# Two-layer streaming encoder with a top-2 mixture of 16 experts: rows gathered and results scattered by each item, in token order

**Profiler page.** The page is one execution under the profiler, slowest core; times in us unless marked ns, Lnnn a source line. Parts: engine busy times, 40 slices in busy tenths (PEclk is TensorE's granted clock), DMA queues, the critical chain, the costliest instruction groups (busy, mean ns, idle before and its releaser), DMA issues. The chain is left out here.

```text
span 1796.0 us, 22567 instructions
## 1 busy us (share of the span) xinstructions
PE 1472.0 (82%) x7931; PEld 1156.5 (64%) x7939; DVE 956.8 (53%) x1311; ACT 870.9 (48%) x1522; POOL 413.4 (23%) x296
## 2 busy tenths in 40 slices
PE   3399999997835999999816999999886189999980
PEld 0387777765624888878615877777565178787860
DVE  0545442214273887877646433443335469777755
ACT  2233334445033787877614333433322258777853
POOL 1200111110133344334342000000012324343323
PEclk8699999999966999999956999999988589999985
DMA  8855553132044999999751334442243269999954
GB/s 279 344 179 194 176 174 101 66 142 83 11 168 190 377 403 394 404 388 404 290 191 47 96 101 125 141 132 72 72 152 141 111 259 410 396 384 399 391 213 172
DMA packets 153295, 393.97 MB, mean 219 GB/s; under 512 B 14708, under 2 KB 76916, under 8 KB 127108
## 3 DMA queue, kind: packets, MB, share of 16 engines
q1 hardware_dynamic: 145672, 368.65, 55.4%
q0 software_dynamic: 7552, 24.39, 3.7%
HBM read 341.87 MB, written 51.12 MB: 219 GB/s over the span
## 5 line engine op out<-in xcount | busy, mean ns | idle before, releaser
L597 PE MATMUL bank<-ring_r,arena_r 128*128 128x512 f32 x816 | 322.8, 396 | 0.0
L596 PE MATMUL bank<-ring_r,hT_r 128*128 128x384 f32 x640 | 238.7, 373 | 4.3 <-DVE ring_r L651 4.3
L598 PE MATMUL bank<-ring_r,work_r 128*128 128x384 f32 x640 | 216.5, 338 | 0.0
L597 PE MATMUL bank<-ring_r,hT_r 128*128 128x384 f32 x640 | 216.4, 338 | 0.0
L1839 DVE TENSOR_TENSOR ring_r<-ring,arena_r 128x1024 fp32r<-128x1024 f32 x102 | 143.1, 1429 | 64.8 <-ACT arena_r L1833 64.6
L597 PEld LDWEIGHTS bank<-ring_r,arena_r 128*128 128x128 f32 x816 | 156.5, 192 | 31.5
L1839 DVE TENSOR_TENSOR ring_r<-ring,work_r 128x1024 fp32r<-128x1024 f32 x102 | 152.1, 1516 | 26.2 <-ACT work_r L1833 26.2
L1833 ACT ACTIVATE hT_r<-ring 128x1024 fp32r<-128x1024 f32 x136 | 136.2, 1054 | 60.0 <-DMA ring<-in_w_gate 60.0
L1833 ACT ACTIVATE arena_r<-ring 128x1024 fp32r<-128x1024 f32 x136 | 135.8, 1051 | 41.2 <-DMA ring<-in_w_down 40.9
L1839 DVE TENSOR_TENSOR ring_r<-ring,hT_r 128x1024 fp32r<-128x1024 f32 x102 | 128.7, 1289 | 47.5 <-ACT hT_r L1833 46.2
L596 PEld LDWEIGHTS bank<-ring_r,hT_r 128*128 128x128 f32 x640 | 121.1, 189 | 45.5 <-issue 43.5
(11 more groups left out here) (333 smaller groups left out, 2901.6 us busy)
## 6 DMA issues: line engine op xcount, KB each, us to landing
ring<-in_w_gate SPq DMA_DIRECT2D x68, 1024.0 KB, 7.6
ring<-in_w_up SPq DMA_DIRECT2D x68, 1024.0 KB, 7.8
ring<-in_w_down SPq DMA_DIRECT2D x68, 1024.0 KB, 8.0
bc<-in_w_ada SPq DMA_DIRECT2D x40, 1024.0 KB, 6.9
arena<-slot_rows SPq DMA_DIRECT2D x34, 512.0 KB, 9.3
slot_rows<-arena SPq DMA_DIRECT2D x34, 512.0 KB, 9.8
slot_rows<-arena SPq DMA_DIRECT2D x1, 12800.0 KB, 41.1
bc<-in_w_in_even SPq DMA_DIRECT2D x64, 192.0 KB, 3.2
```

The costliest lines, as they stand in the source:

```text
L596: nc.tensor.matmul(acc, rows_hi, w_hi, start=first, stop=False)
L597: nc.tensor.matmul(acc, rows_hi, w_lo, start=False, stop=False)
L598: return nc.tensor.matmul(acc, rows_lo, w_hi, start=False, stop=last)
```

**Starting point.**

| what | value |
|---|---|
| time, median of 3 runs | 1803.03 us (1801.99 to 1809.63) |
| the profiled execution: its own time | 1797.81 us |
| its span | 1796.0 us |
| busy: PE, DVE, ACT, POOL | 82%, 53%, 48%, 23% of the span |
| mean DMA rate over the span | 219 GB/s |
| 700 to 740 us (items of layer 0): PE busy, granted clock | 39.89 of 40 us, 1.00 |
| 700 to 740 us: mean busy share of the DMA engines, rate | 1.01, 397 GB/s |
| zeroing of slot_rows: one DMA of 12,800 KB | 41.1 us from issue to landing |
| rows in, rows out: 34 DMAs each of 512 KB | 9.3 and 9.8 us from issue to landing |
| indirect DMAs, 20 into and 20 out of slot_rows | GpSimd's median 962 and 953 ns each |

**Computes.**

```python
def _moe(h, w_router, b_router, w_gate, w_up, w_down):
    B, T, D = h.shape
    t = h.reshape(B * T, D)
    s = jax.nn.sigmoid((t @ w_router).astype(jnp.float32))
    sel = s + b_router.astype(jnp.float32)
    grp_score = lax.top_k(sel.reshape(-1, N_GROUPS, EXPERTS_PER_GROUP), TOP_K)[0].sum(-1)
    grp = jnp.argmax(grp_score, axis=-1)
    in_grp = (jnp.arange(N_EXPERTS) // EXPERTS_PER_GROUP)[None, :] == grp[:, None]
    _, idx = lax.top_k(jnp.where(in_grp, sel, -jnp.inf), TOP_K)
    w = jnp.take_along_axis(s, idx, axis=-1)
    w = w / jnp.sum(w, axis=-1, keepdims=True)
    gates = jnp.sum(jax.nn.one_hot(idx, N_EXPERTS, dtype=jnp.float32) * w[..., None], axis=1)
    a = jax.nn.silu(jnp.einsum('nd,edf->nef', t, w_gate)) * jnp.einsum('nd,edf->nef', t, w_up)
    a = a * gates[:, :, None].astype(a.dtype)
    return jnp.einsum('nef,efd->nd', a, w_down).reshape(B, T, D)
...
        h = _rmsnorm(x, wts['norm_ffn'][l]) * (1.0 + sc2) + sh2
        x = x + g2 * _moe(h, wts['w_router'], wts['b_router'], wts['w_gate'][l], wts['w_up'][l], wts['w_down'][l])
```

**Modification.** The route phase now inverts the slot table on the chip: VectorE turns each token's slots into one-hot rows, ten matmuls on TensorE bring row number and gate to their slot, and VectorE writes two index tables (slot_tok: which token row a slot reads; slot_out: which row of the result it writes; unused slots get an index out of bounds, which the DMA leaves out) and slot_gate. The normed rows are stored plainly into moe_in (544 rows). Each item gathers its valid rows from there and scatters its valid results into moe_out (2 x 544 rows, in token order), both as one indirect DMA on GpSimd between its low-part splits. ScalarE applies the gate as it takes the results out of PSUM. In combine SyncE loads both result rows of a tile with plain DMAs, and the gating on ScalarE is gone. slot_rows, its zeroing and the ten scatters and ten gathers of each layer are gone.

```diff
@@ -102,7 +102,8 @@
             return r32(ap).bitcast(F32)
-        slot_rows = nc.dram_tensor("slot_rows", (SLOTS, D), F32, kind="Internal").ap()
+        moe_in = nc.dram_tensor("moe_in", (TOK, D), F32, kind="Internal").ap()
+        moe_out = nc.dram_tensor("moe_out", (2 * TOK, D), F32, kind="Internal").ap()
         mod_rows = nc.dram_tensor("mod_rows", (2, 2, 6 * D), F32, kind="Internal").ap()
...
@@ -540,8 +545,6 @@
         def norm_pool(pool, name):
             s, o = NORM, NORM_NO[name]
-            if name == "norm_mix0":
-                pool.memset(zeros, 0.0).then_inc(g["zero_rows"], 1)
             if name.startswith("norm_mix"):
                 for flat in (hT_flat, hT2_flat):
                     pool.tensor_copy(r32(flat[:, KD * TOK:HT_LEN]), ones[:, 0:P - DEC])
...
@@ -759,9 +761,6 @@
                 elif c < 16:
                     ada_bias(sp, 1, c, c - 12)
-            sp.wait_ge(g["zero_rows"], 1)
-            sp.dma_start(slot_rows.rearrange("(n p) d -> p n d", p=P),
-                         zeros.unsqueeze(1).to_broadcast([P, MAX_ITEMS, D])).then_inc(g["zeroed"], 16)
             sp.wait_ge(g["phase"], PH["norm_mix0"])
             fuse_load(sp, 0, 1)
             chunk_load(ada_chunk(0, 0))
@@ -1061,8 +1060,6 @@
                 r, n = rows(t), nkeys(t)
                 if u >= 2:
                     act.wait_ge(DF["pt"], u - 1)
-                else:
-                    act.wait_ge(g["zeroed"], 16)
                 for c in range(2):
                     o = 8 * (u % 2) + c
                     act.wait_ge(DF["m"], 2 * u + c + 1)
...
@@ -1844,6 +1840,16 @@
         rt = arena[:, 5120:9216]
         e_rows = rt[0:NE, 3200:3200 + TOK]
+        rt2 = arena[:, 10240:14336]
+        slot_hot = rt2[:, 0:1280].rearrange("p (n s) -> p n s", s=P)
+        item_ge = rt2[:, 1280:1540].rearrange("p (n i) -> p n i", i=MAX_ITEMS + 1)
+        item_hot = rt2[:, 1540:1790].rearrange("p (n i) -> p n i", i=MAX_ITEMS)
+        item_val = rt2[:, 1790:2290].rearrange("p (n i) -> p n i", i=2 * MAX_ITEMS)
+        row_no, item_0, slot_no = rt2[:, 2290:2300], rt2[:, 2300:2326], rt2[:, 2326:2454]
+        slot_of, slot_in, items_below = rt2[:, 2454:2464], rt2[:, 2464:2474], rt2[:, 2474:2484]
+        row_of, unused, second = rt2[:, 2484:2509], rt2[:, 2509:2534], rt2[:, 2534:2559]
+        assert MAX_ITEMS == 25
+
         def rv(i, n=TILES * NE):
             return rt[:, 96 * i:96 * i + n]
@@ -1862,6 +1868,13 @@
                 last = nc.tensor.matmul(bank[1][:, NE * (e + 1):NE * (TILES + 1)].rearrange("p (t e) -> p t e", e=NE),
                                         ones_b[:, :], m, start=False, stop=e == TILES - 1, skip_group_check=True)
             last.then_inc(s["pos"], 1)
+            for c in range(2):
+                pe.wait_ge(s[("near", "far")[c]], l + 1)
+                for t in range(TILES):
+                    r, ct = rows(t), TILES * c + t
+                    last = nc.tensor.matmul(bank[2][:, 0:2 * MAX_ITEMS], slot_hot[0:r, ct, :], item_val[0:r, ct, :],
+                                            start=ct == 0, stop=ct == 2 * TILES - 1)
+            last.then_inc(s["map"], 1)
             phase_end("pe", pe)
         def route_act(act, l):
@@ -1885,19 +1898,34 @@
                       allow_small_or_imprecise_dtypes=True)
             pool.iota(rt[:, 2960:3040], pattern=[[0, NE], [P, TILES]], base=0, channel_multiplier=0,
                       allow_small_or_imprecise_dtypes=True)
+            pool.iota(row_no.rearrange("p (c t) -> p c t", c=2), pattern=[[TOK, 2], [P, TILES]], base=1, channel_multiplier=1,
+                      allow_small_or_imprecise_dtypes=True)
+            pool.iota(item_0, pattern=[[P, MAX_ITEMS + 1]], base=0, channel_multiplier=0, allow_small_or_imprecise_dtypes=True)
+            pool.iota(slot_no, pattern=[[1, P]], base=0, channel_multiplier=0, allow_small_or_imprecise_dtypes=True)
             pool.memset(mask_b[:, :], 0.0)
             pool.drain()
             pool.memset(rt[:, 2960:2961], -1.0)
             pool.memset(rv(1), 1.0).then_inc(s["cnt"], 1)
-            pool.wait_ge(s["done"], l + 1)
-
-            for t in range(TILES):
-                r = rows(t)
-                for c in range(2):
-                    pool.indirect_dma_start(slot_rows, bass.IndirectOffsetOnAxis(ids[0:r, c, t:t + 1], 0),
-                                            h_rows[0:r, t, :], None).then_inc(s["scat"], 16)
-            pool.wait_ge(s["scat"], 16 * 2 * TILES * (l + 1))
+            pool.wait_ge(s["h"], 32 * (l + 1))
+            pool.wait_ge(s["slots"], l + 1)
+            item_rows_in(pool, layer_first(pool, l), 0)
             phase_end("pool", pool)
+
+        def item_rows_in(pool, n, i):
+
+            pool.tensor_copy(now_tok[:, :], slot_tok[:, bass.ds(i, 1)]).then_inc(MO["now_tok"], 1)
+            pool.wait_ge(MO["now_tok"], n + 1)
+            settle(pool)
+            pool.indirect_dma_start(m_x, None, moe_in, bass.IndirectOffsetOnAxis(now_tok[:, :], 0),
+                                    bounds_check=TOK - 1, oob_is_err=False).then_inc(MO["x"], 16)
+
+        def item_rows_out(pool, n, i):
+
+            pool.tensor_copy(now_out[:, :], slot_out[:, bass.ds(i, 1)]).then_inc(MO["now_out"], 1)
+            pool.wait_ge(MO["now_out"], n + 1)
+            settle(pool)
+            pool.indirect_dma_start(moe_out, bass.IndirectOffsetOnAxis(now_out[:, :], 0), m_y, None,
+                                    bounds_check=2 * TOK - 1, oob_is_err=False).then_inc(MO["y"], 16)
         def route_dve(dve, l):
             s = RT
@@ -1975,9 +2003,28 @@
             lk.do(dve.tensor_tensor(T3(dst, NE), T3(dst, NE), bt(st, NE), ALU.add))
             for c, oh in enumerate((oh1, oh2)):
                 lk.do(dve.tensor_tensor(tmp, dst, oh, ALU.mult))
-                lk.do(dve.tensor_reduce(m1, T3(tmp, NE), X, ALU.add))
-                lk.do(dve.tensor_copy(ids[:, c, :], m1))
-            dve.drain().then_inc(s["done"], 1)
+                lk.do(dve.tensor_reduce(slot_of[:, TILES * c:TILES * (c + 1)], T3(tmp, NE), X, ALU.add))
+            n = 2 * TILES
+            wide = lambda v, k: v.unsqueeze(2).to_broadcast([P, n, k])
+            lk.do(dve.tensor_tensor(item_ge, wide(slot_of, MAX_ITEMS + 1), item_0.unsqueeze(1).to_broadcast([P, n, MAX_ITEMS + 1]), ALU.is_ge))
+            lk.step(dve.tensor_reduce(items_below, item_ge[:, :, 1:MAX_ITEMS + 1], X, ALU.add))
+            lk.do(dve.tensor_tensor(item_hot, item_ge[:, :, 0:MAX_ITEMS], item_ge[:, :, 1:MAX_ITEMS + 1], ALU.subtract))
+            lk.step(dve.scalar_tensor_tensor(out=slot_in, in0=items_below, scalar=-float(P), in1=slot_of, op0=ALU.mult, op1=ALU.add))
+            lk.step(dve.tensor_tensor(item_val[:, :, 0:MAX_ITEMS], item_hot, wide(row_no, MAX_ITEMS), ALU.mult))
+            lk.do(dve.tensor_tensor(item_val[:, :, MAX_ITEMS:2 * MAX_ITEMS], item_hot,
+                                    wide(gates[:, :, :].rearrange("p c t -> p (c t)"), MAX_ITEMS), ALU.mult))
+            for c in range(2):
+                ct = slice(TILES * c, TILES * (c + 1))
+                dve.tensor_tensor(slot_hot[:, ct, :], bt(slot_no, P), be(slot_in[:, ct], P), ALU.is_equal).then_inc(s[("near", "far")[c]], 1)
+            dve.wait_ge(s["map"], l + 1)
+            lk.step(dve.tensor_copy(slot_gate[:, :], bank[2][:, MAX_ITEMS:2 * MAX_ITEMS]))
+            lk.do(dve.tensor_scalar(row_of, bank[2][:, 0:MAX_ITEMS], -1.0, None, ALU.add))
+            lk.step(dve.tensor_scalar(unused, row_of, 0.0, 4.0 * TOK, ALU.is_lt, ALU.mult))
+            lk.do(dve.tensor_scalar(second, row_of, float(TOK), -float(TOK), ALU.is_ge, ALU.mult))
+            lk.do(dve.tensor_tensor(row_of, row_of, unused, ALU.add))
+            lk.step(dve.tensor_copy(slot_out[:, :], row_of))
+            lk.do(dve.scalar_tensor_tensor(out=slot_tok[:, :], in0=second, scalar=1.0, in1=row_of, op0=ALU.mult, op1=ALU.add))
+            dve.drain().then_inc(s["slots"], 1)
             grid = rt[0:1, 2560:2560 + MAX_ITEMS * NE].rearrange("p (n e) -> p n e", e=NE)
             lk.do(dve.tensor_tensor(grid, item[0:1, :].unsqueeze(2).to_broadcast([1, MAX_ITEMS, NE]),
@@ -2015,56 +2062,44 @@
             sp.wait_ge(g["phase"], PH[f"out{l}"])
             for c in "gud":
                 load(c, 0)
+            o = NORM_NO[f"norm_ffn{l}"]
+            sp.wait_ge(NORM["shifted"], 3 * o + 3)
+            sp.wait_ge(NORM["shift_v"], 2 * o + 2)
+            sp.dma_start(moe_in[0:SEQ, :].rearrange("(t p) d -> p t d", p=P), h_rows[:, 0:NT, :]).then_inc(RT["h"], 16)
+            sp.dma_start(moe_in[SEQ:TOK, :], h_rows[0:DEC, NT, :]).then_inc(RT["h"], 16)
             sp.wait_ge(g["phase"], PH[f"route{l}"])
-            if l == 0:
-                sp.sem_inc(s["y"], 16)
-            first, last, last_1, end = first_item(sp, l), item_no(sp, "last"), item_no(sp, "last-1"), item_no(sp, "end")
-
-            def slot(n):
```

(145 more changed lines are left out.)

**Forecast.** The prediction took TensorE to bound the kernel while the items run. Its gains, 2 x 2 (items) + 2 x 6 (routing) + 17 (combination) + 2 (zeroing) = 35 us against 1803, gave 1768 us, range 1752 to 1796.

**After the run.** Change in run time: -0.45%.

The changed kernel takes 1795.23 us in the median of 20 runs (1781.33 to 1806.05), the kernel before 1803.30 us in the median of 20 (1790.46 to 1811.34). The ratio is 0.9955 with a 95% interval of 0.9933 to 0.9977: 8 us faster, where 35 us were forecast.

A forecast was written before the change was run, and what follows sets the result against it.

The forecast's parts named there:

- the seams: Routing and combination, between the item loops: said to hold the gain, 2 x 6 + 17 us of the 35.
- Routing: Routing phase of each layer: first transposes start near 547 instead of 553.42, a gain of 6 us a layer.
- Combination: Combining results after the items: one scatter, plain loads and no gating gain 11 us in layer 0, 6 in layer 1.
- Zeroing: The zeroing DMA of 12.8 MB goes: worth perhaps 2 us, since TensorE is busy there.
- Items: Item loop: row traffic roughly halves, but TensorE bounds at 18.10 us an item, so only 2 us a layer.
- Slower by GpSimd's indirect DMAs between its splits: Item loop: 1.5 us longer per item, 51 us over 34 items, ending near 1819 us; slower by over 0.5%: 0.09.
- the sum: Whole kernel: items 2 x 2, routing 2 x 6, combination 17, zeroing 2, together 35 us off 1803.

**Why the prediction was wrong.**

The main cause of the measured outcome: the item loop, where a gain of 4 us was forecast, lost time, because GpSimd's scatter of the last results and its small index copy stood ahead of GpSimd's low-part split of the up weights and pushed that split onto VectorE's. With the split put ahead of the scatter (the exchange), and all work kept, the kernel takes 1762.61 us instead of 1795.23 (ratio to the kernel before 0.9782 instead of 0.9955).

In the two profiled executions the seams (routing and combination) gained 22.2 us of the 29 forecast; the items with the last results of each layer lost 12.9 us; the attention of layer 1 and the final norm took 6.4 us more. What is left is 2.7 us between the two spans, and 8 us between the medians.

- Routing, said to give 6 us a layer: right. It gave 6.0 and 5.1 us, since one gather hidden behind VectorE's splits replaced ten scatters and a load of 512 KB.
- Combination, said to give 11 and 6 us: right in layer 0 for the most part (9.1 us), too much in layer 1 (2.0 us). In the kernel before VectorE waited 4.54 us in the middle of layer 0's combination for a gated tile, and only 1.06 us in that of layer 1, so there was less to win there.
- Zeroing, said to give perhaps 2 us: no gain is seen. The stretch from which the 41.1 us DMA of 12.8 MB went took 491.2 us with it and 488.8 to 493.5 us, 491.2 in the mean, in seven kernels without it.
- Items, said to gain 2 us a layer because TensorE alone bounds them: this is the step that failed. They lost 2.9 and 6.5 us in the profiled execution. The prediction read one period of 18.10 us and a window with 39.89 of 40 us busy, concluded that TensorE filled the items, and put GpSimd's added work at nothing in its sum. The mean period before was 18.42 us, and the period that TensorE alone sets, which recurs to 0.01 us, is 17.79 us. Over the items of both layers TensorE stood idle for 16.2 us, in 18 places, each time for VectorE's elementwise product, which follows VectorE's splits; 6.6 us of that were in the first item of each layer and 9.6 in the others. So the splits had nothing to spare in many items, and about half of the 20 us by which the periods exceeded 17.79 us hung on them. More items in the timeline would have shown it.
- Slower by GpSimd's indirect DMAs between its splits was named as the strongest way to the other side, at 1.5 us an item, with a chance of 9% for slower. The mechanism was the right one, and its size in the mean was 18.72 - 18.42 = 0.30 us an item; but that stands against a gain, not against nothing. With the scatter behind the up split the mean period is 18.11 us, so the order costs 0.6 us an item, 19.4 us over both layers in the profiled executions, and without it the items take 10.0 us less than in the kernel before, not 4.
- That the kernel with the exchange, at 1762.61 us, ends 5 us under the forecast of 1768 is not the sum come true: in its profiled execution the items and last results took 10.6 us less than in the kernel before, where 4 were forecast, and the combinations, with the final norm, gained 11.3 us where 17 were forecast.

How the loss works, by the changed kernel's timeline: a VectorE split alone takes 1.21 us, one that meets GpSimd's own split, a subtraction of the same shape, up to 3.44 us. The Trainium skill's page "GPSIMD Engine Reference", section "Key points", says that GpSimd shares its SBUF interfaces with VectorE and contends with VectorE instructions that have two SBUF inputs; the trace agrees: these splits have two, and each of the 92 among the changed kernel's 306 that took over 1.3 us met a split of GpSimd. The scatter with its copy held GpSimd for 3 us (2.9 us in the median of 34) between ScalarE's evictions and the up split. Over the 34 items the up split began 0.61 us ahead of VectorE's in the median and not 1.35 us. In one of the items where it led by 0.22 us, each later split slid into the next one of GpSimd, and VectorE's product came so late that TensorE stood for 1.73 us and then started seven matmuls at 1.2 GHz.

That the scatter side is to blame was shown from three more directions: with the results stored by SyncE in slot order (which leaves out their right place) and the gather kept on GpSimd the kernel took 1776.96 us; with the scatter kept and the rows loaded by SyncE (which leaves out their choice) it took 1790.36 us; with only the scatter's index copy moved to ScalarE it took 1770.12 us. GpSimd's up split led by 1.50, 0.31 and 1.28 us in the median of these three, and by 1.52 us in the kernel with the exchange. Of the seven kernels with the new routing, the two in which it led by under 1 us took 1790 and 1795 us, and the five in which it led by 1.28 us or more took 1763 to 1777 us.

What stays open: the attention of layer 1 took 432.8 us in the changed kernel's profiled execution, 426.1 to 430.8 us in those of the six kernels tried, and 427.9 us before, with the same instructions. The two longest, 432.8 and 430.8 us, have the lowest granted clock in its first 40 us (0.57; the other six have 0.59 to 0.65), so the clock may be a part of it, but no run isolates that. Between the spans of the changed kernel and of the one with the exchange lie 33.6 us: 19.4 in the items, 4.1 in the last results of the layers, 6.7 in this attention and 3.4 elsewhere. So the order of GpSimd's work is shown to cost the 19.4 us of the items, and what lies outside them is measured but not explained. How much of the items' 10.0 us against the kernel before comes from the lighter traffic, and how much from a schedule that happens to fit better than the old one, wasn't separated either.

**What to carry to other kernels.**

When work is put on an engine between two of its steps, ask what stands behind it in that queue, and on whose instructions the delayed step will land: put the work whose result is awaited last (here the scatter) behind the step that others wait for sooner. Read several periods of a loop before calling it bound by its busiest engine; the short period that recurs is the floor, and the distance of the mean from it is what waits cost. A single window in which TensorE was busy for 39.89 of 40 us hid that the mean period lay 0.6 us above the floor.

**What the runs showed of the hardware.**

- GpSimd's copy of one int32 column (128x1) for the gather took 1.18 us in the median of 34: the 30 copies that ran beside one of VectorE's splits took 1.17 to 1.26 us, the four others 0.18 to 0.57 us. The indirect DMA instruction that uses the column came about 0.9 us after it. So the small copy was nearly as dear as the indirect DMA instruction itself (1.0 to 2.0 us).
- While GpSimd's index copies and indirect DMA instructions ran, VectorE's splits of 128x1024 kept their 1.21 to 1.23 us (90 splits); only GpSimd's own splits held them up, to 3.44 us at most in the changed kernel.
- An index out of bounds doesn't come free: the queue's packets went from 7,552 to 12,352 at equal bytes (24.39 and 24.40 MB), and the trace's packets of 4 bytes in it from 1,408 to 6,208. Of these 4,800 more, 28 more DMAs x 16 engines = 448 are the semaphores' and 4,352 the unused slots (34 items x 2 x 128 indices - 4,352 valid rows). Each took about 9 ns of a DMA engine where a row of 4,096 bytes took 159 ns.
